# Square sums and scales of two head groups taken apart and moved in a two-layer hybrid trunk

**Trace summary.** How to read it: one execution, slowest core, us unless ns; L and a number is a source line. 1 busy time by engine, 2 the same in 40 slices (tenths; PEclk the granted TensorE clock), 3 DMA queues, 4 the chain that set the end, 5 groups by cost and what they waited for, 6 DMA issues and landing times. The chain is left out here.

```text
span 878.1 us, 15932 instructions
## 1 busy us (share of the span) xinstructions
PE 815.7 (93%) x5981; PEld 607.8 (69%) x5981; DVE 655.4 (75%) x1297; ACT 380.1 (43%) x682; POOL 62.1 (7%) x73
## 2 busy tenths in 40 slices
PE   3898999899999899999998999999999999999995
PEld 0586765579864577777777867568985476787774
DVE  2256887566555889999977769685557589999977
ACT  2201201144334577787822021115533376878762
POOL 0000230130000000000000014123000000000000
PEclk9999999799999999999999999999999999999998
DMA  8999975931023479999888949380000519999961
GB/s 311 376 310 334 320 258 191 307 109 69 3 98 107 180 244 359 358 357 362 288 284 251 329 167 336 117 292 3 4 2 1 191 46 321 363 351 350 361 248 49
DMA packets 135434, 197.77 MB, mean 225 GB/s; under 512 B 14272, under 2 KB 87730, under 8 KB 135346
## 3 DMA queue, kind: packets, MB, share of 16 engines
q1 hardware_dynamic: 134194, 195.50, 64.7%
q10 hardware_dynamic: 1152, 1.05, 0.5%
HBM read 194.44 MB, written 1.05 MB: 223 GB/s over the span
## 5 line engine op out<-in xcount | busy, mean ns | idle before, releaser
L2202 DVE TENSOR_TENSOR gate_up_low<-weight_ring,gate_up_high 128x1024 fp32r<-128x1024 f32 x128 | 150.4, 1218 | 8.2 <-ACT gate_up_high L1540 6.1
L1540 ACT ACTIVATE gate_up_high<-weight_ring 128x1024 fp32r<-128x1024 f32 x128 | 131.4, 1057 | 55.3 <-DMA weight_ring<-in_moe_w_up_dram 45.5
L1230 PE MATMUL bank<-gate_up_high,slot_T_high 128*128 128x512 f32 x256 | 104.2, 407 | 0.4 <-DVE slot_T_low L2319 0.3
L1231 PE MATMUL bank<-gate_up_low,slot_T_high 128*128 128x512 f32 x256 | 101.5, 396 | 0.0
L1232 PE MATMUL bank<-gate_up_high,slot_T_low 128*128 128x512 f32 x256 | 101.3, 396 | 0.0
L817 PE MATMUL bank<-activations_T,weight_ring 128*128 128x256 f32 x416 | 94.1, 389 | 4.0 <-ACT activations_T L1427 2.4
L836 PE MATMUL bank<-weight_ring,activations_T 128*128 128x384 f32 (+2 forms) x256 | 94.9, 527 | 2.3 <-DMA weight_ring<-in_w_in_dram 2.3
L817 PEld LDWEIGHTS bank<-activations_T,weight_ring 128*128 128x128 f32 x416 | 81.1, 196 | 15.8 <-issue 4.3
L836 PEld LDWEIGHTS bank<-weight_ring,activations_T 128*128 128x128 f32 x256 | 48.6, 193 | 42.7 <-issue 19.0
L2202 DVE TENSOR_TENSOR down_low<-weight_ring,down_high 128x1024 fp32r<-128x1024 f32 x64 | 75.5, 1222 | 0.3 <-DVEq L489 0.3
L1546 ACT ACTIVATE down_high<-weight_ring 128x1024 fp32r<-128x1024 f32 x64 | 67.7, 1058 | 14.7 <-DMA weight_ring<-in_moe_w_down_dram 14.7
(11 more groups left out here) (356 smaller groups left out, 1339.0 us busy)
## 6 DMA issues: line engine op xcount, KB each, us to landing
modulation_ring<-in_w_mod_dram SPq DMA_DIRECT2D x44, 1024.0 KB, 6.6
weight_ring<-in_moe_w_gate_dram SPq DMA_DIRECT2D x64, 512.0 KB, 4.8
weight_ring<-in_moe_w_up_dram SPq DMA_DIRECT2D x64, 512.0 KB, 6.0
weight_ring<-in_moe_w_down_dram SPq DMA_DIRECT2D x32, 1024.0 KB, 6.1
weight_ring<-in_w_in_dram SPq DMA_DIRECT2D x9, 2048.0 KB, 11.4
weight_ring<-in_w_out_dram SPq DMA_DIRECT2D x4, 2048.0 KB, 11.2
weight_ring<-in_w_mod_dram SPq DMA_DIRECT2D x4, 1024.0 KB, 12.1
weight_ring<-in_w_in_dram SPq DMA_DIRECT2D x2, 1608.0 KB, 9.8
```

The lines of the kernel that those rows point to most:

```text
L1230: mm(out_, a_hi, b_hi, start=start, stop=False)
L1231: mm(out_, a_hi, b_lo, start=False, stop=False)
L1540: A(parts(gu_hi[j], 4 * c)[part], parts(ring[:, j], 4 * c)[part], ACT.Copy).then_inc(s_guhi[c], 1)
L2202: tt(lo, w, hi.bitcast(F32), ALU.subtract).then_inc(lo_sem, 1)
```

**Starting point.**

| | us |
|---|---|
| median of 3 runs | 874.72 (874.01 to 878.08) |
| the profiled execution | 879.89 |
| its span | 878.1 |
| TensorE busy | 815.7 (93%) |
| VectorE busy | 655.4 (75%) |
| ScalarE busy | 380.1 (43%) |
| GpSimd busy | 62.1 (7%) |

**Reference program.**

```python
mix = jnp.concatenate([rms_norm(o_nsa, norm_nsa_out[l]), rms_norm(o_moba, norm_moba_out[l]), o_rwkv], axis=-1)
x = x + g1 * (mix @ w_out[l])

def rms_norm(x, gain):
    xf = x.astype(jnp.float32)
    y = xf * lax.rsqrt(jnp.mean(xf * xf, axis=-1, keepdims=True) + NORM_EPS)
    return (y * gain.astype(jnp.float32)).astype(x.dtype)
```

**Modification.** The square sums of the six heads' rows are taken by ScalarE as soon as head 11 is added, those of the four heads' rows after head 15, both ahead of the evictions of `ys0` and `ys1`. There are now three mean squares and three inverse roots in a layer in place of two; VectorE waits for each of the first two roots only ahead of the scaling that reads it. Both sums of the state outputs (`y_sum`) come after the scaling. The unread product ahead of the transposes of the second layer is taken out.

```diff
                 next_rows(2)
-                if l == DEPTH - 1:
-                    unread("mT0", 1)
                 pe.wait_ge(s_o, l + 1)
...
+                act.wait_ge(s_on, 2 * l + 1)
+                square_sum(a, [(onsa[:, t, :], NSA_W) for t in range(TB)], 2)
+                act.sem_inc(s_ss, 1)
+                act.wait_ge(s_on, 2 * l + 2)
+                square_sum(a, [(omob[:, t, :], MOBA_W) for t in range(TB)], 4)
+                act.sem_inc(s_ss, 1)
                 free(A(yT[:, 0:2, :], take("ys0")[:].rearrange("p (a t) -> p a t", a=2), ACT.Copy))
                 free(A(yT[:, 2, :], take("ys1")[:, 0:SEQ], ACT.Copy))
-                act.wait_ge(s_on, l + 1)
-                square_sum(a, [(onsa[:, t, :], NSA_W) for t in range(TB)] + [(omob[:, t, :], MOBA_W) for t in range(TB)], 2)
-                act.sem_inc(s_ss, 1)
...
-                rstd(l * 2, 1, 2, 4)
-                rstd(l * 2, 2, 6, 2)
+                rstd(l * 3, 1, 2, 2)
+                rstd(l * 3, 2, 4, 2)
+                rstd(l * 3, 3, 6, 2)
...
                             free(ins)
+                            if u == 11:
+                                d.sync()
+                                drained(dve, l, "O11")
+                                dve.sem_inc(s_on, 1)
...
                 dve.sem_inc(s_on, 1)
-                drained(dve, l, "ys1")
-                def y_sum(c2):
-
-                    b = take(f"yu{c2}")
-                    y4 = yT.rearrange("p i (t c s) -> p c t i s", t=TB, c=2)[:, c2]
-                    free(tt(y4, b[:, 0:RW].rearrange("p (t i s) -> p t i s", t=TB, i=3), y4, ALU.add))
-
-                y_sum(0)
-                mean_square(1, 2, [(2, 4, NSA_W), (4, 6, MOBA_W)])
+                mean_square(1, [(2, 4, NSA_W)], False)
+                mean_square(2, [(4, 6, MOBA_W)], False)
+                dve.wait_ge(s_rstd, l * 3 + 1)
                 for t in range(TB):
                     d(ts(onsa[:, t], onsa[:, t], stat[:, 2 + t:3 + t], None, ALU.mult))
+                dve.wait_ge(s_rstd, l * 3 + 2)
                 for t in range(TB):
                     ins = ts(omob[:, t], omob[:, t], stat[:, 4 + t:5 + t], None, ALU.mult)
                     if t == 0:
                         d(ins)
                 ins.then_inc(s_o, 1)
-                y_sum(1)
+                drained(dve, l, "ys1")
+                def y_sum(c2):
+
+                    b = take(f"yu{c2}")
+                    y4 = yT.rearrange("p i (t c s) -> p c t i s", t=TB, c=2)[:, c2]
+                    free(tt(y4, b[:, 0:RW].rearrange("p (t i s) -> p t i s", t=TB, i=3), y4, ALU.add))
+
+                y_sum(0), y_sum(1)
```

More of the change, by code:

```diff
@@ L1566, in _ @@
                 act.sem_inc(s_ss, 1)
-                act.wait_ge(s_rstd, l * 2 + 2)
+                act.wait_ge(s_rstd, l * 3 + 3)
                 A(xn_hi[:, 1], xs[:, 1], ACT.Copy, scale=stat[:, 7:8]).then_inc(s_xhi, 1)
@@ L1812, in seq, with mean_square @@
                         d(s_())
-                def mean_square(n, at, cols):
-                    dve.wait_ge(s_ss, l * 2 + n)
+                def mean_square(n, cols, wait=True):
+                    dve.wait_ge(s_ss, l * 3 + n)
                     for c0, c1, w in cols:
@@ L1821, in mean_square @@
                     ins.then_inc(s_ms, 1)
-                    dve.wait_ge(s_rstd, l * 2 + n)
+                    if wait:
+                        dve.wait_ge(s_rstd, l * 3 + n)
                 def normalised(t):
@@ L2148, in _ @@
                 dve.sem_inc(s_on, 1)
+                mean_square(1, [(2, 4, NSA_W)], False)
+                mean_square(2, [(4, 6, MOBA_W)], False)
+                dve.wait_ge(s_rstd, l * 3 + 1)
+                for t in range(TB):
+                    d(ts(onsa[:, t], onsa[:, t], stat[:, 2 + t:3 + t], None, ALU.mult))
+                dve.wait_ge(s_rstd, l * 3 + 2)
+                for t in range(TB):
+                    ins = ts(omob[:, t], omob[:, t], stat[:, 4 + t:5 + t], None, ALU.mult)
+                    if t == 0:
+                        d(ins)
+                ins.then_inc(s_o, 1)
                 drained(dve, l, "ys1")
@@ L2229, in _ @@
                 free(v.tensor_copy(xsT[:, 4:8, P:SEQ], b[:].rearrange("p (k n) -> p k n", k=4)))
-                mean_square(2, 6, [(6, 8, D)])
+                mean_square(3, [(6, 8, D)])
                 b = take("route")
```

**Forecast.** The prediction took the kernel around the change to be bound by a hand-over, not an engine's load. Gains of 0.95 (first layer) and 2.65 us (second) made 3.6: 874.72 - 3.6 = 871.1 us, range 869.7 to 873.4.

**Effect.** Run time stayed within half a per cent, down by 0.37%.

| | before | after |
|---|---|---|
| median, 20 runs each | 877.12 (872.09 to 879.80) | 873.05 (868.71 to 876.87) |
| ratio to before, 95% interval | 1 | 0.9963 [0.9948, 0.9979] |
| span of the profiled execution | 878.1 | 873.7 |
| its mean granted clock | 0.978 | 0.977 |

By the ratio the gain is 0.37%, 3.2 us of 877 with an interval of 1.8 to 4.6; the two medians themselves lie 4.1 apart. Single executions of one and the same kernel lie up to 8 us apart here, so of two single traces only stretches inside the span are compared, never the whole spans. The two shortest profiled executions (spans 868.8 and 869.1) have a mean granted clock of 0.988, the other six 0.977 to 0.981.

What follows compares the result with a forecast made beforehand.

Steps and rivals of the forecast that it cites:

- the starting time: Whole kernel: the time before the change, taken as 874.72 us, from which the gain of 3.6 was subtracted.
- lay beside the wait: Second layer, ahead of the transposes: TensorE's unread product, at 657.00, overlaps the wait; taking it out gives nothing more.
- the early scale: Second layer: the six heads' squares fall into ScalarE's idle time (6.66 us), and their scale is formed early.
- the two gaps: Waits before the transposes in both layers: 0.95 us won in the first, 2.65 in the second, 3.6 together.
- the ways to a slower kernel: Late evictions and state sums delay head sums; TensorE's clock falls without the product: about 876 us; slower had chance 0.04.
- 1.12: Second layer, after the change: leaving the unread product in would now cost its 1.12 us.
- Where the kernel is bound at this place: Before the second layer's transposes: bound by a hand-over through ScalarE, GpSimd and VectorE to TensorE, not an engine's load.
- The second layer, 2.65 us: Scaled rows ready near 656.4, before TensorE is free just ahead of 657.00; transposes start about 657.05, 2.65 us earlier.
- The scale of the six heads, said to be formed early: Second layer: formed early after the six heads' squares, leaving two squares, a smaller root and two scalings behind the last head.
- The first layer, 0.95 us: Rows ready near 245; TensorE's modulation product until 247.14 becomes the limit, so of transposes at 248.11 only 0.95 is won.
- Late evictions hidden behind the transposes: Moved evictions delay the state sums about a microsecond, hidden because TensorE wants those only after 1.28 us of transposes.
- The gains reach the end: Behind both places: some 27 us of output products keep TensorE full, expert loads follow its progress; both gains reach the end.

**Why the prediction was right or wrong.**

The main cause of the measured gain is that the scaled rows are handed to TensorE earlier at two places. From TensorE's first state product to its first transpose it took 7.17 us in the second layer before and 4.46 after, and 7.18 and 6.17 in the first: 3.72 us together. The measured gain is 0.37% [0.21%, 0.52%] of 877 us, 3.2 us.

Two steps failed. In the sum it was the first term, the starting time; in the mechanism it was the statement that the unread product, a product of constants that TensorE did in the second layer while it waited for the rows, lay beside the wait. A third, the early scale, did not happen and cost nothing. What the two gaps would give was sized rightly, to 0.1 us.

- **Starting time: the term of the sum that failed.** The forecast of 871.1 us was 874.72, a median of 3 runs, less 3.6. Over 20 runs the kernel before takes 877.12, 2.4 us more, and the kernel after 873.05. Counted from 874.72 the kernel after is only 1.7 us faster, less than half of the 3.6; against the 20 runs it is 3.2 by the ratio and 4.1 by the medians, and the 3.6 lies inside the interval of 1.8 to 4.6. The absolute time was 2 us too low; that it still lies in the stated range, near its upper end, is owed to the range's width. The three early runs were a sample from executions that spread by 8 us.
- **The unread product: the step of the mechanism that failed.** I wrote that it lay beside the wait, so that taking it out gives nothing more, and priced it by its place in the queue alone. In the trace of the kernel before the clock stayed at 1.00 through a wait of 2.72 us with the product in it. In that of the same kernel with only the product taken out, TensorE idled 2.38 us, the granted clock fell to 0.50 behind the transposes, and the way to the first output product took 9.51 us instead of 5.78. The kernel took 878.49 us (ratio 1.0022 [0.9997, 1.0047]), so the loss is shown in one trace and not by the times. The changed kernel, with its rows held back by 2.8 us through six added squares and no product in the gap, lost its clock in the same way (8.12 us to the first output product instead of 5.81). The change itself has no such gap: its transposes follow TensorE's own products, and the clock behind them was 1.00. I had the clock among the ways to a slower kernel, but without saying what it hangs on: by these traces on whether a gap without work remains, and not on the product as such. The other half of that step held, though 1.12 was too much: put back into the change, the product moved the transposes by 0.96 us and the time by about 1.3, within its uncertainty.
- **Where the kernel is bound at this place.** It was read as a hand-over through four engines with TensorE waiting. Right: the transposes' row before names 1.59 us of idle time ended by VectorE, after it names none.
- **The second layer, 2.65 us.** Measured 2.71. The scaling ends 0.77 us before TensorE is free, as forecast (about 0.6). With the six heads' squares put back behind the last head the distance was 5.22 us, with the evictions put back in front 4.92: with either part undone 2.0 to 2.3 us remain, and the two overlap, since TensorE's own products set 4.46. Of the 2.71 us, 0.96 need the unread product to be out as well.
- **The scale of the six heads, said to be formed early.** This did not happen. Their squares were early (at 645), but VectorE takes the mean square only behind the last head, at 651.47, and the root starts at 651.72. It cost nothing at this place: GpSimd was free again 0.36 us before the root of the four heads' rows could start, and that root ends the chain.
- **The first layer, 0.95 us.** Measured 1.01, for the reason given: TensorE's modulation product becomes the limit. It used to end 0.97 us before the transposes; now they start at 245.35, just as it ends (243.49 + 1.92).
- **Late evictions hidden behind the transposes.** Right in the second layer: the second state sum ended at 655.67, and the head sums started at 656.15, straight behind the transposes. In the first layer the two stand at 244.16 and 246.50.
- **The gains reach the end.** Supported: with eight unread products added in each layer the two distances grew by 14.2 us and the median time by 13.9, and the stretch behind the second layer's first transpose was 218.4 us before, 218.7 after and 218.6 there.
- **The chances.** I gave 0.71 to a time within 0.5%, and the ratio 0.9963 is within it; but its interval lies wholly below 1. The gain is real, however small, and "within 0.5%" should not be read as "no change".

**What to carry to other kernels.**

When a chain through several engines ends in a wait of the busiest engine, move ahead of it whatever does not need the last producer, and put behind it whatever the waiting engine does not read yet; count the gain only down to the point where that engine's own queue becomes the limit. Work that nobody reads may be holding a clock up: price it by what the engine does behind the gap, and take it out together with the gap, not alone. Take the starting time from many runs where single ones spread by 8 us and the gain is 3.

**What the runs showed of the hardware.**

An idle gap of 2.38 or 2.46 us of TensorE, behind a stretch in which it had been busy nearly all the time, went with the half clock in both traces that had one (granted 0.50 for 5 us and more). A wait of 2.72 us with 1.12 us of work in it did not, in the one trace that had it. In the first layer the clock fell some five microseconds behind the start of the transposes in two traces of eight, after 0.67 us of idle time in one and after none at all in the other (the kernel after), so having no idle gap is no guarantee. Nor does such a dip belong to a kernel: it came in some executions and not in others.
